# Two moves in the order of work: conditioning pieces ahead of the sixth panel, imaginary B blocks behind the modulation of x

**Profiler page.** The page is one execution under the profiler, slowest core; times in us unless marked ns, Lnnn a source line. Parts: engine busy times, 40 slices in busy tenths (PEclk is TensorE's granted clock), DMA queues, the critical chain, the costliest instruction groups (busy, mean ns, idle before and its releaser), DMA issues.

```text
span 715.7 us, 8932 instructions
## 1 busy us (share of the span) xinstructions
PE 633.9 (89%) x3538; PEld 388.7 (54%) x3538; DVE 297.3 (42%) x425; ACT 199.6 (28%) x388; POOL 115.6 (16%) x140
## 2 busy tenths in 40 slices
PE   1689999996999989999999998799999997787884
PEld 0256788874766767667886775434443432232221
DVE  5899796246106566334594636400000000000025
ACT  5478624333124313112003036022212221212111
POOL 6894000020000321001000001111112120111001
PEclk9999999998999999999999999799999999999998
DMA  9933031288555657765440189799999999999962
GB/s 364 424 148 114 21 118 25 109 301 300 207 190 221 244 182 276 262 267 176 173 180 0 49 338 400 270 397 419 420 422 419 418 423 420 419 421 421 371 255 88
DMA packets 30505, 191.00 MB, mean 267 GB/s; under 512 B 5883, under 2 KB 6399, under 8 KB 15232
## 3 DMA queue, kind: packets, MB, share of 16 engines
q1 hardware_dynamic: 20672, 167.50, 58.8%
q0 software_dynamic: 8208, 18.89, 7.3%
q10 hardware_dynamic: 1584, 4.04, 1.4%
HBM read 184.49 MB, written 16.40 MB: 281 GB/s over the span
## 4 chain that ended last, share of the span: by engine, by line
PE 69%; DMA 17%; DVE 6%; SPq 3%; ACT 2%; issue 2%; POOL 0%; DVEq 0%; POOLq 0%; ACTq 0%
PE bank L510 34%; DMA working<-in_p_down 9%; PE bank L856 9%; PE bank L886 6%; DMA weights<-in_p_ada 5%; SPq L1017 3%; PE bank L489 2%; PE bank L609 2%; PE bank L460 1%; PE bank L918 1%; PE bank L519 1%; PE bank L833 1%; PE bank L597 1%; ACT working L1148 1%; PE bank L579 1%
## 5 line engine op out<-in xcount | busy, mean ns | idle before, releaser
L510 PE MATMUL bank<-parts,parts 128*128 128x512 f32 x1080 | 261.2, 400 | 3.7 <-DVE working L1596 2.0
L510 PEld LDWEIGHTS bank<-parts,parts 128*128 128x128 f32 x1080 | 201.7, 189 | 64.1 <-issue 14.9
L856 PE MATMUL bank<-weights,working 128*64 128x512 f32 x352 | 82.0, 615 | 12.6 <-DMA weights<-in_p_up 11.3
L1773 DVE TENSOR_TENSOR working<-working,bank 128x256 f32<-128x256 f32 x16 | 6.7, 421 | 197.7 <-ACT working L1290 197.7
L856 PEld LDWEIGHTS bank<-weights,working 128*64 128x64 f32 x352 | 28.9, 141 | 63.3 <-issue 51.0
L1502 DVE TENSOR_TENSOR parts<-weights,parts 128x4096 fp32r<-128x4096 f32 (+1 forms) x10 | 40.0, 3999 | 39.3 <-ACT parts L1138 39.2
L886 PE MATMUL bank<-weights,working 128*64 128x512 f32 x176 | 40.4, 597 | 6.6 <-issue 4.9
L856 PE MATMUL bank<-working 128*64 128x512 f32 x160 | 35.8, 594 | 4.3 <-DMA working<-in_p_up 4.3
L1933 POOL DMA_INDIRECT working<-n_rows,working x16 | 16.2, 1014 | 142.0 <-PE bank L833 129.9
L1290 ACT ACTIVATE working<-bank 128x256 f32<-128x256 f32 x16 | 6.2, 385 | 111.0 <-PE bank L856 111.0
L1309 ACT ACTIVATE working<-bank,working 128x512 f32<-128x512 f32 x32 | 20.4, 684 | 58.4 <-PE bank L886 58.4
(11 more groups left out here) (289 smaller groups left out, 735.1 us busy)
## 6 DMA issues: line engine op xcount, KB each, us to landing
weights<-in_p_up SPq DMA_DIRECT2D x21, 2048.0 KB, 23.9
weights<-in_p_in SPq DMA_DIRECT2D x11, 2048.0 KB, 8.7
weights<-in_p_down SPq DMA_DIRECT2D x10, 2048.0 KB, 23.7
working<-in_p_up SPq DMA_DIRECT2D x8, 2048.0 KB, 33.7
working<-in_p_ada SPq DMA_DIRECT2D x12, 1024.0 KB, 5.8
working<-in_p_down SPq DMA_DIRECT2D x10, 1024.0 KB, 27.7
weights<-in_p_ada SPq DMA_DIRECT2D x4, 2048.0 KB, 19.0
weights<-in_p_ada SPq DMA_DIRECT2D x4, 1024.0 KB, 7.0
```

The source lines that it names most:

```text
L510: ins = mm(o[:, :], x[:, k, 128 * t:128 * t + 128], w[:, k, lo:lo + 512], start=k == 0 and n == 0, stop=k == kt - 1 and n == 2)
L856: ins = mm(ps[2 + u][64 * e:64 * e + 64, :], xgT[:, u, k, 64 * e:64 * e + 64], ups[slot][:, e, 512 * k:512 * k + 512], start=k == 0, stop= ...
```

**Old kernel.**

| what | before |
|---|---|
| time, median of 3 runs (lowest to highest) | 716.06 us (715.6 to 721.48) |
| span of the profiled execution (its own record, first to last instruction) | 715.7 us |
| TensorE busy (PE), share of the span | 633.9 us, 89% |
| VectorE busy (DVE) | 297.3 us, 42% |
| ScalarE busy (ACT) | 199.6 us, 28% |
| mean granted TensorE clock, share of full speed | 0.974 |
| chain that ended last: PE, DMA, DVE | 69%, 17%, 6% of the span |
| of it, DMA of conditioning weights | 5% |

**Task.**

```python
mod = jax.nn.silu(c) @ p['w_ada'] + p['b_ada']             # 1024 -> 6 * 1024
sh1, sc1, gt1, sh2, sc2, gt2 = jnp.split(mod, 6, axis=-1)
n = modulate(rmsnorm(x, p['norm1']), sh1, sc1)             # n * (1 + scale) + shift
proj = n @ p['w_in']                                       # 1024 -> 11 panels of 512 columns
u, q, k, v, g, gate_a, gate_b = jnp.split(proj, offsets, axis=-1)
...
# in s5_mixer, by s5_discretise; bu_re, bu_im drive the diagonal state
bb_re = f_re[..., None] * b_re - f_im[..., None] * b_im
bb_im = f_re[..., None] * b_im + f_im[..., None] * b_re
bu_re = jnp.einsum('blgj,gpj->blgp', uf, bb_re)
bu_im = jnp.einsum('blgj,gpj->blgp', uf, bb_im)
```

**Change tried.** SyncE's program issues pieces 0, 1, 2 of conditioning part 1 behind panel 5 (before: 0, 1), pieces 3 to 6 behind panel 6 (before: 2 to 5), and piece 7 behind panel 7 (before: 6 and 7). VectorE's program writes the imaginary B blocks after `modulate` instead of before `scales`. Waits, buffers and arithmetic stay.

```diff
                 if key in (("in", 5), ("in", 6)):
-                    for k in ((0, 1), (2, 3, 4, 5))[key[1] - 5]:
+                    for k in ((0, 1, 2), (3, 4, 5, 6))[key[1] - 5]:
                         ada1_load(k)
                 if key == ("in", 7):
-                    ada1_load(6)
                     ada1_load(7)
                     glu_load()
...
             b_by_lag(0, SUB)
             mod_rows(0)
-            b_by_lag(1, ADD)
             scales(1, V_N1, 0)
             modulate("xT", 1, 0)
+            b_by_lag(1, ADD)
             run(nc.vector.tensor_copy(bd, bst[:, :, :, LC - 1, :]), "bd_ready")
```

**Predicted.** TensorE was taken to set the time around the change, standing still twice for data: 716.06 - 8.1 - 0.7 = 707.2 us, plus 0.5 allowed for a small wait on the fourth piece, gives 707.7 us, range 705.5 to 712.5.

**Outcome.** Change in run time: -1.2%.

The changed kernel takes 708.22 us (median of four runs, 706.57 to 711.34) beside 715.83 us for the kernel before. The ratio is 0.9883, with a 95% interval of 0.9861 to 0.9906: 8.4 us less, between 6.7 and 9.9.

A forecast was written before the change was run, and what follows sets the result against it.

The forecast's parts named there:

- The wait (5.49 us) and the slow matmuls behind it: At TensorE's third conditioning step: waiting for the third weight piece and slower matmuls cost 5.49 + 0.86 + 1.76 = 8.1 us, all saved.
- The slow matmuls belong to the wait: Behind the third piece's wait: step at 1.93 us, next projection 7.60 instead of 5.84, counted as 0.86 + 1.76 us saved.
- The fourth piece: Conditioning weights now queued behind the sixth panel: land near 174 us, wanted about 175.5, in time; 0.5 us allowed for waiting.
- The strongest counter-case: Link already full: fourth piece some 6 us late, wait moves one step, VectorE's 2.4 us slip reaches TensorE: 718 us; slower 0.03.
- VectorE modulating first: Before the first projection: modulating ahead of the imaginary B blocks starts that projection 0.7 us sooner.
- VectorE's slip of some 2.4 us: VectorE's work after the later B blocks slips 2.4 us, off the path; transposes reading them come a dozen us later.
- All behind follows TensorE: After the conditioning steps: everything, expert weights' stream included, follows TensorE, so the summed saving should reach the end, 707.2 us.

**Why the prediction was right.**

The main cause: before the change TensorE stood still for 5.49 us for the third 1 MB piece of conditioning weights, because SyncE had queued it 0.37 us behind the 2 MB sixth panel although its buffer had been free for about 6 us. Issued at the moment the buffer came free, the piece is there in time: it landed 8.5 us later, at 166.4, and was wanted at 170.3. With that one load moved alone, and VectorE's order and the later pieces as before, the kernel took 710.03 us against 717.13, a ratio of 0.9904; with all of SyncE's new order 709.96 us, 0.9911. The whole change measured 0.9883 (708.22 against 715.83 us). That the forecast of 707.7 us lies within 0.5 us of 708.22 is in part luck: the traces bear out the terms of its sum one by one, but the times of SyncE's order alone give 6.4 us by the ratio, with an interval from 3.8 to 8.9, where the sum has 8.1.

- *The wait (5.49 us) and the slow matmuls behind it (0.86 for the step, 1.76 for the tile) cost 8.1 us.* Right in the trace. With SyncE's order alone the eighth conditioning step starts at 205.32 us instead of 213.18, 7.9 us earlier from an equal start; 0.2 us of the difference is the small wait named next.
- *The slow matmuls belong to the wait.* Right, and shown: with six unused matmuls put into the wait, the step took 1.07 us (1.93 before) and the tile 5.84 (7.60), the granted clock rose from 0.69 to 1.00, and the eighth conditioning step started 2.4 us earlier with the piece landing no earlier. So of the 8.1 us some 5.5 are the wait and 2.6 the clock that it costs. The times of that kernel (0.9982, with an interval from 0.9962 to 1.0003) don't show whether the 2.4 us reach the end. The Trainium skill (TensorE: Matmul & The Clock Gate, section "HAM oscillation — how this bites in real kernels") tells the same of a kernel whose waits for transfers let the clock fall, so that the work behind each starts at the lower clock; the 0.69 here agrees.
- *The fourth piece, now behind the panel, lands near 174, wanted at 175.5, so just in time; 0.5 us allowed.* The margin was smaller than stated: it landed 12.64 us after its issue, at 175.67, with SyncE's order alone, and cost 0.21 us; with the third piece moved alone it landed after 12.6 us and cost 0.2. In the profiled execution of the whole change it landed after 12.1 us and cost nothing. The strongest counter-case, that the wait only moves on by one step, did not come about.
- *VectorE modulating first starts the first projection 0.7 us sooner.* The mechanism is right and its size in the trace too: with VectorE's order alone the projection started 3.06 us after the transposes instead of 3.88. Of these 0.82 us, 0.67 are VectorE's earlier start on the scales of the modulation. The rest was in no step of the prediction: this operation took 0.30 us instead of 0.56, and an addition behind it 0.82 instead of 0.69. Whether it reaches the end is open: that kernel's ratio is 0.9999 (0.9979 to 1.0018), and 0.7 us is half of what this interval can tell. In the profiled execution of the whole change the projection started 3.93 us after the transposes, 0.87 later than with VectorE's order alone: the scales took 0.93 us instead of 0.30, and the addition 1.04 instead of 0.82. In both kernels the scales ended 0.08 to 0.10 us, and the addition 0.55 us, after a product of GpSimd that was running when they began, which fits a wait for GpSimd. Beside an execution that started as late in the old order (4.42 us) some 0.5 us are left.
- *VectorE's slip of some 2.4 us stays off the path.* Right, though the slip was larger: with VectorE's order alone its next operation behind the B blocks started at 43.52 us instead of 40.11, 3.4 later, since the blocks took 4.18 us there instead of 3.17. Five small loads that wait for the blocks in SyncE's order, which the prediction left out, also went out 6.9 us later (43.52 instead of 36.61), and the next panel behind them was still issued 0.8 us earlier than before. With VectorE's order alone the first conditioning step starts 0.82 us earlier than before, as the first projection does, so nothing on VectorE held TensorE up between the two.
- *All behind follows TensorE, the expert stream too.* Right: with SyncE's order alone the experts' first matmul starts 9.5 us earlier, the closing sums 8.75 us, and the span is 8.6 us shorter. Some 1.6 of the 9.5 us arise behind the eighth step, where the lower clock falls on other matmuls in each execution (right ahead of the experts one group took 5.17 us at a granted clock of 0.50 in the kernel before, and 2.70 us here).

Of the expectations written after the prediction one failed and others stay undecided by the times. The one that failed: from the profile of the whole change, where the modulation took 3.93 us as before, the VectorE part was taken to be worth nothing. That profile had another start, and comparing it with before across unequal starts hid the gain. The undecided ones: moving the loads was to give a ratio of 0.9885, and gave 0.9911 with all of SyncE's order and 0.9904 with the third piece alone, with intervals that hold 0.9885; filling the wait was to take 713.2 us, and took 716.55, with an interval that just holds the ratio expected.

**What to carry to other kernels.**

In an engine's ordered program of loads, a load is late by all that is written ahead of it: compare when its buffer came free with when it was issued, and move it ahead of the large load if its buffer comes free before that load may be issued (here 156.2 against 161.96 us). Then the large load is not held up. Count with a wait what TensorE loses behind it, from the rows at either clock; here that was another 2.6 us on top of 5.5. And where two profiles start unequally, compare distances between rows, not their times.

**What the runs showed of the hardware that was not expected.**

The start of the kernel differs between executions although the instructions there are the same. Just before the modulation, TensorE's last two conditioning steps of part 0 start at 30.6 us in all six profiles, but take 1.92 us in four and 3.31 or 3.49 in two (the whole change, and the third piece alone). The kernel before, then the kernel after:

```profile
30.64 1.92 PE L471 MATMUL bank<-weights,working 128*32 128x512 f32 x16 [1.34 <-DMA weights<-in_p_ada]
```

```profile
30.61 3.31 PE L471 MATMUL bank<-weights,working 128*32 128x512 f32 x16 [2.65 <-DMA weights<-in_p_ada]
```

In the two slow ones TensorE had idled 2.6 us ahead of these matmuls, in the other four 1.2 to 1.3. These stretches, with columns as above, are of the kernel after:

```profile
20.00:30.00 10.00, 6.59 (x40) 1.87 (x40) 9.45 (x17) 4.95 (x11) 9.14 (x12) 1.00 0.99 417
30.00:34.00 4.00, 3.39 (x17) 0.74 (x18) 0.39 (x1) 1.23 (x2) 3.53 (x7) 0.62 1.05 443
```

And these of the kernel before:

```profile
20.00:30.00 10.00, 6.21 (x40) 2.40 (x40) 9.45 (x17) 4.96 (x11) 9.14 (x12) 0.83 1.00 422
30.00:33.00 3.00, 2.36 (x21) 0.93 (x22) 0.72 (x2) 1.04 (x2) 2.69 (x5) 1.00 1.10 464
```

The granted clock dips at a different moment (0.83 before 30 us in one, 0.62 behind it in the other), and the later dip, which falls on the path, costs 1.4 or 1.6 us. The third piece alone shows the late dip with VectorE's old order, and nothing that the change moves runs before 30.6 us, so the change did not cause it. The Trainium skill (TensorE: Matmul & The Clock Gate, section "What's actually happening") says that the number of matmuls at the lower clock differs between runs of one kernel; these rows agree. The times of one kernel spread too, from 713.24 to 717.81 us for the kernel with the filled wait; how much of that is this dip, no run shows.

VectorE's one operation of 72 columns that scales the modulation took 0.30, 0.56, 0.93 or 0.95 us in these profiles, with the same operands. In all six it ended 0.08 to 0.10 us after the GpSimd product that was running when it began. With VectorE's order alone (its 35.95 row stands above) that product was:

```profile
35.42 0.73 POOL L1856 TENSOR_TENSOR working<-working 128x256 f32<-128x256 f32 x1
```

With the third piece alone:

```profile
37.14 1.90 POOL L1851 TENSOR_TENSOR working<-working 128x512 f32<-128x512 f32 x1
...
38.18 0.95 DVE L1444 SCALAR_TENSOR_TENSOR working<-working 128x72 f32<-128x72 f32 x1
```

The products ended at 36.15 and 39.04 us, the operation at 36.25 and 39.13. The Trainium skill (SBUF — State Buffer, section "Who interferes with whom") says that a VectorE instruction with two inputs in SBUF contends with a GpSimd instruction that reads SBUF. The rows agree, six out of six, though no run here took GpSimd's work away. So what an earlier start of VectorE is worth depended here on which GpSimd product it met.
